# Layer 1's query, key and value projections from high and low parts, with the query weights earlier in the weight stream

## What was changed

For layer 1 alone, `uq` and `ukv` leave DIRECT. The nope part of the query weights becomes four pieces, the key/value weights two; the normed latents `cqT` and `ckvT` get high and low parts as well, in parts of `hx`. The rotary columns stay full float32. The two query items move ahead of the six modulation items of the latents in STREAM; their slots count as free by `pieces_used`, which TensorE raises by four behind the rotary matmuls. ScalarE and VectorE split the query weights beside the in projection; ScalarE splits the key/value weights ahead of copying the queries out of PSUM, VectorE ahead of the rotary queries. Some semaphores of other places are merged.

```diff
-DIRECT = ("cache", "uq", "ukv", "pool", "ada")
+DIRECT = {(kind, l) for kind in ("cache", "uq", "ukv", "pool", "ada") for l in range(DEPTH)} - {("uq", 1), ("ukv", 1)}
...
         latents = ada("latents", l)
-        out += latents[:-2] + [("uq", l, 0), ("uq", l, 1)] + latents[-2:] + [("pool", l, 0), ("ukv", l, 0)]
+        query = [("uq", l, 0), ("uq", l, 1)]
+        out += (query + latents if l else latents[:-2] + query + latents[-2:]) + [("pool", l, 0), ("ukv", l, 0)]
...
@@ free: when SyncE may overwrite a slot
             if kind == "ada":
                 eng.wait_ge(ada_used, ADA_ITEMS * l + j + 1)
-            elif kind in DIRECT:
-                eng.wait_ge(direct_used, 4 * l + DIRECT_USED[kind, j])
+            elif (kind, l) in DIRECT:
+                eng.wait_ge(direct_used, DIRECT_USED[kind, l, j])
+            elif kind == "uq":
+                eng.wait_ge(pieces_used, PIECE0[n + 1])
             else:
                 eng.wait_ge(low_ready, PIECE0[n + 1])
...
@@ ScalarE, mixer
-                upto(min(end("in", l, IN_LAST[l]) + AHEAD, within("in", l, IN_LAST[l])))
+                upto(end("uq", l, 1) if l else min(end("in", l, IN_LAST[l]) + AHEAD, within("in", l, IN_LAST[l])))
...
                 if l:
                     take_rows(4)
-                act.wait_ge(direct_used, 4 * l + DIRECT_USED["uq", 0])
+                    for m in range(KQ):
+                        act.wait_ge(qkvn_ready, 1 + m + 1)
+                        A(query_part(m, 0), cqT[:, m, :], ACT.Copy).then_inc(ch_ready, 1)
+                    act.wait_ge(qkvn_ready, 1 + KQ + 1)
+                    A(ckv_parts[:, 0, :, :], ckvT, ACT.Copy).then_inc(ch_ready, 1)
+                    upto(end("ukv", l, 0))
+                    act.wait_ge(pieces_used, end("uq", l, 1))
+                else:
+                    act.wait_ge(direct_used, DIRECT_USED["uq", l, 0])
                 A(qT[:, 0:2, :], ps[:, 4, :], ACT.Copy)
                 A(qT[:, 2:4, :], ps[:, 5, :], ACT.Copy)
                 A(qpe, ps[:, 3, :], ACT.Copy).then_inc(qraw_ready, 1)
...
@@ VectorE, mixer
+                if l:
+                    dve.wait_ge(qkvn_ready, 1 + KQ)
+                    for m in range(KQ):
+                        dve.wait_ge(ch_ready, m + 1)
+                        V.tensor_tensor(query_part(m, 1), cqT[:, m, :], query_part(m, 0), ALU.subtract).then_inc(cl_ready, 1)
...
+                if l:
+                    dve.wait_ge(qkvn_ready, 1 + KQ + 1)
+                    dve.wait_ge(ch_ready, KQ + 1)
+                    V.tensor_tensor(ckv_parts[:, 1, :, :], ckvT, ckv_parts[:, 0, :, :], ALU.subtract).then_inc(cl_ready, 1)
+                    upto(end("ukv", l, 0))
 
                 dve.wait_ge(qpe_rot_done, l + 1)
...
@@ TensorE
+            def by_parts(out, stationary, moving, start, stop):
+                for n, (i, j) in enumerate(((0, 0), (0, 1), (1, 0))):
+                    last = mm(out, stationary[i], moving[j], start=start and n == 0, stop=stop and n == 2, skip_group_check=True)
+                return last
+
+            def queries_by_parts(l):
+                def nope(k, h):
+                    hi, lo = piece(first("uq", l, 0) + (k if k < 2 else 2 + h // 2), PIECE // NOPE)
+                    return hi[:, h if k < 2 else h % 2, :], lo[:, h if k < 2 else h % 2, :]
+                for h in range(NH):
+                    for k in range(KQ):
+                        pe.wait_ge(cl_ready, k + 1)
+                        last = by_parts(half_bank(4 + h // 2, h % 2), nope(k, h), (query_part(k, 0), query_part(k, 1)), k == 0 and h % 2 == 0, k == KQ - 1)
+                pe.wait_ge(qkvn_ready, 1 + KQ + 1)
+
+            def rotary(l, wq):
...
+                if l:
+                    last.then_inc(pieces_used, 4)
+                else:
+                    last.then_inc(direct_used, 1)
...
@@ TensorE, mixer, keys
-                    last = direct(ps[:, b, 0:3 * 128], [w[:, k, h * 256:h * 256 + NOPE] for k in range(KK)], ckvT)
+                    if l:
+                        nope = slice(h * 256, h * 256 + NOPE)
+                        for k, (hi, lo) in enumerate(parts):
+                            last = by_parts(ps[:, b, 0:3 * 128], (hi[:, 0, nope], lo[:, 0, nope]), (ckv_parts[:, 0, k, :], ckv_parts[:, 1, k, :]), k == 0, k == KK - 1)
+                    else:
+                        last = direct(ps[:, b, 0:3 * 128], [w[:, k, h * 256:h * 256 + NOPE] for k in range(KK)], ckvT)
```

More of the change, by code:

```diff
@@ L264 @@
 MOE0 = -(-N0 // SLOTS) * SLOTS
-PIECE0 = [2 * sum(x[0] not in DIRECT for x in STREAM[:n]) for n in range(N0 + 1)]
+PIECE0 = [2 * sum(x[:2] not in DIRECT for x in STREAM[:n]) for n in range(N0 + 1)]
 MP0 = PIECE0[N0]
@@ L287 @@
     ARRIVED.append(_count[_n % SLOTS])
-DIRECT_USED = {("cache", 0): 1, ("uq", 0): 2, ("uq", 1): 2, ("pool", 0): 3, ("ukv", 0): 4}
+DIRECT_USED = {("cache", 0, 0): 1, ("uq", 0, 0): 2, ("uq", 0, 1): 2, ("pool", 0, 0): 3, ("ukv", 0, 0): 4, ("cache", 1, 0): 5, ("pool", 1, 0): 6}
 def expert_items():
@@ L514, in program, with query_part @@
         Yt = cst[:, C_CNT:C_CNT + 512]
+        ckv_parts = hx[:, 0:3, :, :].rearrange("p a s n -> p (a s n)").rearrange("p (s m t) -> p s m t", s=2, m=KK)
+        def query_part(m, part):
+            return hx[:, NH + m, part, :]
         gate = xT[:, :, :].rearrange("p k t -> p (k t)").rearrange("p (b d) -> p b d", b=2)
@@ L523, in program @@
         cleared, router_ready = sem("cleared"), sem("router_ready")
-        lgT_ready, lg_turned = sem("lgT_ready"), sem("lg_turned")
+        routing_ready, lg_turned = sem("routing_ready"), sem("lg_turned")
         vecT_done, vecT_ready, ident_in = sem("vecT_done"), sem("vecT_ready"), sem("ident_in")
@@ L539, in program @@
         rtqk_ready, qkvn_ready, kpe_ready = (sem(x) for x in ("rtqk_ready", "qkvn_ready", "kpe_ready"))
+        ch_ready, cl_ready = sem("ch_ready"), sem("cl_ready")
         qraw_ready, qpe_rot_done, qpe_ready = (sem(x) for x in ("qraw_ready", "qpe_rot_done", "qpe_ready"))
@@ L543, in program @@
         pool_ready, pooledh_ready, pooledl_ready = (sem(x) for x in ("pool_ready", "pooledh_ready", "pooledl_ready"))
-        kv_outT_done, kv_out_ready, stored = (sem(x) for x in ("kv_outT_done", "kv_out_ready", "stored"))
+        kv_outT_done, stored = sem("kv_outT_done"), sem("stored")
         fsg_ready, fh_ready, fxh_ready, fx_ready, ffn_done = (sem(x) for x in ("fsg_ready", "fh_ready", "fxh_ready", "fx_ready", "ffn_done"))
-        h2T_done, h2_ready, logits_done, sel_ready, rank_done = (sem(x) for x in ("h2T_done", "h2_ready", "logits_done", "sel_ready", "rank_done"))
+        h2T_done, h2_ready, logits_done, rank_done = (sem(x) for x in ("h2T_done", "h2_ready", "logits_done", "rank_done"))
         e1_ready, top2_ready = sem("e1_ready"), sem("top2_ready")
@@ L592, in shape_of @@
                 return KD, IN_COLS[j][1] - IN_COLS[j][0]
-            return {"ada": (1, ADA_COLS), "out": (KD, 256), "gate": (KD, FC), "up": (KD, FC), "down": (FC // 128, D)}[kind]
+            if kind == "uq":
+                return (2, 1)[j], NH * (NOPE + ROPE)
+            return {"ukv": (KK, NH * (NOPE + VD)), "ada": (1, ADA_COLS), "out": (KD, 256), "gate": (KD, FC), "up": (KD, FC), "down": (FC // 128, D)}[kind]
         def raw_piece(n, half):
@@ L603, in raw_piece @@
                 return a[:, :, half * 256:(half + 1) * 256]
-            if kind == "down":
+            if kind == "uq":
+                a = a.rearrange("p k (h n) -> p k h n", h=NH)[:, :, :, 0:NOPE]
+                return a[:, half, :, :] if j == 0 else a[:, 0, half * 2:half * 2 + 2, :]
+            if kind in ("down", "ukv"):
                 return a[:, half * k // 2:(half + 1) * k // 2, :]
@@ L953, in mixer @@
                     take_rows(1)
-                act.wait_ge(direct_used, 4 * l + DIRECT_USED["pool", 0])
+                act.wait_ge(direct_used, DIRECT_USED["pool", l, 0])
                 for g in range(NG):
@@ L963, in mixer @@
                 last.then_inc(k_ready, 1)
-                upto(min(PIECE0[ITEM["ukv", l, 0]] + SPLIT_AHEAD[l], within("ukv", l, 0)))
+                upto(min(first("out", l, 0) + SPLIT_AHEAD[l], within("ukv", l, 0)))
                 for h in range(NH):
@@ L976, in mixer @@
                 A(pT[:, 1, :], ps[:, TURNED_P[1], 0:3 * 128], ACT.Copy).then_inc(pT_low_ready, 1)
-                upto(PIECE0[ITEM["ukv", l, 0]] + 4)
+                upto(first("out", l, 0) + 4)
                 for i in range(2):
@@ L984, in mixer @@
                     act.wait_ge(stored, 32)
-                A(kv_out[:, :], ps[:, 2, 0:KL + ROPE], ACT.Copy).then_inc(kv_out_ready, 1)
-                act.wait_ge(kv_out_ready, l + 1)
+                step(A(kv_out[:, :], ps[:, 2, 0:KL + ROPE], ACT.Copy))
                 act.dma_start(new_ckv[0, l], kv_out[:, 0:KL]).then_inc(stored, 16)
@@ L1304, in take_cache @@
             def take_cache(l):
-                dve.wait_ge(direct_used, 4 * l + DIRECT_USED["cache", 0])
```

(72 more changed lines are left out.)

## The computation

```python
def mixer_inputs(h, w_in, q_norm_g, kv_norm_g, w_uq):
    proj = h @ w_in
    cq, ckv_raw, kpe, u = split(proj, [384, 640, 704])
    q = (rmsnorm(cq, q_norm_g) @ w_uq).reshape(b, s, 4, 128 + 64)
    ckv = rmsnorm(ckv_raw, kv_norm_g)
    return q[..., :128], q[..., 128:], ckv, kpe, u

def expand_kv(ckv, w_ukv):
    kv = (ckv @ w_ukv).reshape(b, s, 4, 128 + 128)
    return kv[..., :128], kv[..., 128:]
```

## The kernel as it stood

| what | value |
|---|---|
| median of 3 runs | 1331.56 us |
| the profiled execution, its own time | 1330.48 us |
| its span in the trace | 1328.7 us |
| PE busy | 1297.7 us (98%) |
| DVE busy | 593.2 us (45%) |
| ACT busy | 357.5 us (27%) |
| chain that ended last | PE 92%, DVE 4%, DMA 2% |
| granted TensorE clock | 0.997; tenths 9 in all 40 slices |
| DMA rate in the experts' slices | about 420 GB/s |
| ScalarE split of a piece of 128x1024 (L851) | 1038 ns, mean of 104 |
| VectorE split of the same (L1185) | 1202 ns, mean of 104 |
| ScalarE idle beside layer 1's in projection, then (before L944) | 8.63 us |
| VectorE idle there (before L1358) | 6.66 us |

### Profiler output for the unedited kernel

How to read it: one execution, slowest core, us unless ns; L and a number is a source line. 1 busy time by engine, 2 the same in 40 slices (tenths; PEclk the granted TensorE clock), 3 DMA queues, 4 the chain that set the end, 5 groups by cost and what they waited for, 6 DMA issues and landing times.

```text
span 1328.7 us, 28221 instructions
## 1 busy us (share of the span) xinstructions
PE 1297.7 (98%) x12158; PEld 840.7 (63%) x12158; DVE 593.2 (45%) x955; ACT 357.5 (27%) x586; POOL 131.3 (10%) x136
## 2 busy tenths in 40 slices
PE   6999999999999999999999999999999999999996
PEld 4758799998858533456666654545666654556542
DVE  5435755555544514803813732561380381373413
ACT  3334644443434400100700610010160060061001
POOL 0120000000030000000401310000140140131000
PEclk9999999999999999999999999999999999999999
DMA  9999986654693999999999999999999999999991
GB/s 349 361 339 328 359 297 192 192 197 146 259 311 129 421 383 422 384 397 402 421 419 417 420 420 417 420 375 395 408 421 418 419 421 418 417 421 419 417 396 43
DMA packets 113618, 471.41 MB, mean 355 GB/s; under 512 B 10123, under 2 KB 48821, under 8 KB 77654
## 3 DMA queue, kind: packets, MB, share of 16 engines
q1 hardware_dynamic: 111152, 463.80, 88.5%
q10 hardware_dynamic: 1766, 3.70, 0.7%
q0 software_dynamic: 576, 2.10, 0.4%
HBM read 465.43 MB, written 4.13 MB: 353 GB/s over the span
## 4 chain that ended last, share of the span: by engine, by line
PE 92%; DVE 4%; DMA 2%; issue 1%; ACT 1%; POOL 0%; SPq 0%; DVEq 0%; POOLq 0%; ACTq 0%
PE ps L2330 40%; PE ps L2376 18%; PE ps L1917 4%; PE ps L1918 4%; PE ps L1919 4%; PE ps L2345 3%; PE ps L1867 2%; PE ps L1965 2%; DMA token_rows<-y_rows,rti 1%; PE ps L2138 1%; PE ps L2139 1%; PE ps L2140 1%; PE ps L1930 1%; PE ps L1931 1%; PE ps L1932 1%; PE ps L2253 1%
## 5 line engine op out<-in xcount | busy, mean ns | idle before, releaser
L2330 PE MATMUL ps<-ering,xg 128*32 128x512 f32 (+1 forms) x6144 | 585.0, 539 | 1.9 <-DVE sq L1711 1.9
L2330 PEld LDWEIGHTS ps<-ering,xg 128*32 128x32 f32 x6144 | 317.3, 109 | 263.3 <-issue 158.7
L2376 PE MATMUL ps<-ering,eT 128*32 128x512 f32 x1176 | 243.4, 593 | 0.0
L2376 PE MATMUL ps<-wsum,eT 128*32 128x512 f32 x392 | 182.8, 594 | 0.0
L1711 DVE TENSOR_TENSOR sq<-sg,ps 128x512 f32<-128x512 f32 (+1 forms) x48 | 29.7, 619 | 329.3 <-PE ps L2330 245.7
L1121 ACT ACTIVATE sg<-ps 128x512 f32<-128x512 f32 (+1 forms) x48 | 26.1, 544 | 539.0 <-PE ps L2330 539.0
L812 POOL TENSOR_TENSOR sq<-ering 128x512 f32<-128x512 f32 x70 | 96.4, 1377 | 725.3 <-DMA ering<-in_moe_w_down 584.0
L1185 DVE TENSOR_TENSOR low<-ring,high 128x1024 fp32r<-128x1024 f32 (+1 forms) x104 | 122.6, 1202 | 71.5 <-ACT high L851 71.3
L2376 PEld LDWEIGHTS ps<-ering,eT 128*32 128x32 f32 x1176 | 94.4, 110 | 49.1 <-issue 31.7
L1917 PE MATMUL ps<-hx,high 128*128 128x256 f32 x432 | 119.8, 277 | 2.3 <-DVE hx L1239 2.3
L1919 PE MATMUL ps<-hx,low 128*128 128x256 f32 x432 | 119.5, 277 | 0.0
(11 more groups left out here) (295 smaller groups left out, 1622.5 us busy)
## 6 DMA issues: line engine op xcount, KB each, us to landing
ering<-in_moe_w_down SPq DMA_DIRECT2D x112, 1024.0 KB, 13.0
ering<-in_moe_w_gate SPq DMA_DIRECT2D x64, 1024.0 KB, 11.2
ering<-in_moe_w_up SPq DMA_DIRECT2D x64, 1024.0 KB, 13.2
ering<-in_moe_w_gate SPq DMA_DIRECT2D x64, 768.0 KB, 10.2
ering<-in_moe_w_up SPq DMA_DIRECT2D x64, 768.0 KB, 11.6
ring<-in_w_ada SPq DMA_DIRECT2D x40, 1024.0 KB, 7.7
ring<-in_ffn_w_gate SPq DMA_DIRECT2D x11, 1024.0 KB, 6.6
ring<-in_ffn_w_up SPq DMA_DIRECT2D x11, 1024.0 KB, 9.6
```

The lines of the kernel that those rows point to most:

```text
L2330: last = mm(ps[32 * c:32 * c + 32, bank, 0:width].rearrange("p (n r) -> p n r", r=64), xg[:, kk, at, 32 * g:32 * g + 32], w[t][:, c, :, :] ...
L2376: last = mm(ps[32 * group:32 * group + 32, bank, :], h, w, start=(n, x) in DOWN_BEGINS, stop=(n, x) in DOWN_ENDS, skip_group_check=True)
```

## Forecast, written ahead of the run

TensorE was taken as the limit in layer 1's mixer. L2043 8.1 us late, less 2.5 us from keys and values, leaves 5.6; about 1 us for pauses and clock gives 1338.0 us, range 1333.5 to 1342.5.

## Measured

Run time went up by 0.8%.

| | before | after |
|---|---|---|
| median | 1331.68 us (4 runs) | 1342.47 us (4 runs, 1341.48 to 1344.74) |
| ratio | | 1.008, 95% interval 1.0068 to 1.0092 |
| profiled execution, its own time; span | 1330.48; 1328.7 us | 1342.08; 1340.3 us |
| PE busy | 1297.7 us (98%) | 1300.9 us (97%) |

The account below looks back on a forecast made before the run.

Parts of the forecast that it names:

- The two links of the delay: Layer 1's mixer: loads wait for the rotary matmuls' end; ScalarE then splits before copying queries; L2043 starts 8.1 us late.
- the three terms of the sum: Layer 1's mixer: L2043 8.1 us late, keys and values giving back 2.5 us, about 1 us for a lower clock.
- The slot of the first query weights is freed only after the rotary matmuls, and three loads wait for it.: Weight stream, layer 1: last modulation item, pool and key/value weights issue only after rotary matmuls, near 376.4, landing near 384.
- ScalarE splits the late key/value weights ahead of copying the queries out, and the rotation waits.: Layer 1's mixer: two splits of about 1.04 us each precede the copy; L2043 starts near 388 instead of 379.80.
- About 1 us for a lower granted clock after the pauses.: TensorE in layer 1's mixer: after two pauses the granted clock may be lower, adding about 1 us.
- The parts save 3.8 us.: TensorE, layer 1: queries save about 1.3 us, keys go from 5.2 to about 4.0, values from 5.3 to about 4.0.
- little waits: Layer 1's queries: the activations' low parts come as the modulation rows beside them end, so hardly any waiting; no size given.
- The strongest way to the other side: Layer 1's loads issue earlier and arrive in time, leaving only the 3.8 us saving: 1327.8 us; faster was given 0.10.

## Review

### Why the prediction was right on the direction and short on the size

1338.0 us had been forecast, 6.4 us more than before, in a range that ended at 1342.5; the measured median of 1342.47 us lies 0.03 us inside it, and two of its four runs lie outside. The two links of the delay were right. That the result stayed inside the range is luck: the three terms of the sum, and one that had been put at nothing, were all off to the same side.

The main cause of the loss is the new place of the query weights in the weight stream. A ring of seven slots gives each load the slot of the item seven places earlier; with the query weights ahead of six modulation items, the last of those, and behind it in SyncE's order the pooling and the key/value weights, could be issued only when the rotary matmuls were done, from 379.3 us on instead of from 365.8 us. With the old order and everything else as changed, the kernel took 1332.46 us against 1342.47 us, 10.0 us less; with the new order in the kernel before and nothing else changed, it took 1338.13 us against 1331.42 us, 6.7 us more.

- *The slot of the first query weights is freed only after the rotary matmuls, and three loads wait for it.* Right, read off the list of items. The modulation item made TensorE pause 4.11 us; this is not added to the next point, since the copy of the queries ends later still.
- *ScalarE splits the late key/value weights ahead of copying the queries out, and the rotation waits.* Right: TensorE stood still for another 4.88 us here. With the copy put ahead of the split the kernel took 1336.56 us, 5.9 us less. The size was short: the rotation moved by 9.55 us against the in projection's end, not 8.1. The rotary matmuls ended 0.58 us sooner than before the change (13.97 instead of 14.55 us after the in projection), where the forecast had put them 1.6 us sooner (the saving counted for the queries gave 1.3 of that). And the first load was issued at 379.3 us and ScalarE could begin at 387.70 us, 8.4 us later, where 7.6 had been given: it took 0.9 us until SyncE had issued the key/value weights, behind two other loads, and then 7.49 us until they had landed, against 6.7 before the change. ScalarE's splits and copies took 0.4 us less than counted.
- *About 1 us for a lower granted clock after the pauses.* Mis-sized. The clock stood at 0.50 from 384.4 to about 396 us, and the stretch from the rotation to the keys took 4.79 us instead of 2.70. With matmuls of constants put into the pauses the clock stayed at 1.00 and that stretch took 2.51 us. So it cost 2.1 to 2.3 us. The Trainium skill ("TensorE: Matmul & The Clock Gate", What's actually happening) has two levels, 1.2 GHz after idling and 2.4 GHz when busy; this trace agrees, with 0.50 and 1.00 and hardly anything between them in stretches that lie wholly on one side.
- *The parts save 3.8 us.* This is the step that failed most. Queries 1.3, keys 1.2 and values 1.3 us had been counted; the timelines show 0.46 (5.38 to 4.92), 0.29 (5.16 to 4.87) and 1.02 us (5.24 to 4.22), 1.8 in all. The matmuls themselves were nearly as fast as forecast: a query product takes 0.35 us where 0.34 had been counted, a key product 0.53 where it was 0.50. But it had been said that little waits, and the queries wait for the low parts of their activations (their first products start 0.43 and 0.76 us apart instead of 0.35); the keys wait, ahead of their last head, for VectorE's low parts of the pooled columns, which came early enough for the slower keys before (0.86 us to the next product instead of 0.53). The splits of the query weights did stay out of the way, as forecast: ahead of the norm sums ScalarE was still idle for 7.40 us and VectorE for 5.21. TensorE in the changed kernel, the third query product and the last head of the keys:

```profile
372.76 0.50 PE L2008 MATMUL ps<-hx,high 128*128 128x256 f32 x2 [0.18 <-DVE hx L1401]
...
399.72 0.62 PE L2008 MATMUL ps<-hx,high 128*128 128x384 f32 x2 [0.17 <-DVE hx L1421]
```

- *Nothing had been counted for VectorE's copies ahead of the scores.* Of the 1.8 us another 1.03 go there: TensorE waits 1.19 us for the scores, where it waited 0.16 us before, because VectorE makes two splits of 1.2 us between its three copies of the values and is now the slower chain. In the kernel with the old order and less pooling, the wait was 1.18 us, and with those two splits put behind the copies and nothing else changed it was gone. TensorE before the change, then VectorE in the changed kernel (L1432 are the copies, L1207 the splits):

```profile
394.12 1.55 PE L2078 MATMUL ps<-hid,arena 128*128 128x128 f32 x8 [0.16 <-issue]
```

```profile
402.46 0.69 DVE L1432 COPY hid<-ps 128x512 f32<-128x512 f32 x1 [2.80 <-PE ps L2008]
403.69 1.23 DVE L1207 TENSOR_TENSOR low<-ring,high 128x1024 fp32r<-128x1024 f32 x1 [0.54 <-ACT high L866]
404.83 0.68 DVE L1432 COPY hid<-ps 128x512 f32<-128x512 f32 x1
405.43 1.22 DVE L1207 TENSOR_TENSOR low<-ring,high 128x1024 fp32r<-128x1024 f32 x1
406.57 0.68 DVE L1432 COPY hid<-ps 128x512 f32<-128x512 f32 x1
```

The sum over the stage in measured terms: 9.55 (rotation) + 2.09 (clock) - 0.29 (keys) - 1.02 (values) + 1.03 (copies ahead of the scores) = 11.36 us, which is how much later the scores start after the in projection; the medians differ by 10.8 us. The forecast's own sum was 8.1 + 1 - 2.5 = 6.6 us, rounded to 1338.0 us. The 4.8 us between the two sums are 1.45 us in the rotation, 1.1 in the clock, 1.2 in keys and values and 1.03 ahead of the scores.

The strongest way to the other side had been that the loads arrive in time and only the 3.8 us remain, 1327.8 us. With the order put back they did arrive in time, and the kernel took 1332.46 us: no gain (ratio 1.0006, interval 0.9996 to 1.0015). That has a cause of its own, which the changed kernel hides: the key/value weights then come early, VectorE's subtractions fall on GpSimd's pooling, and TensorE waits 2.08 us for GpSimd. With GpSimd's products by the window counts left out as well, that wait was gone and the keys started 2.0 us sooner. With both hindrances removed, the wait for GpSimd and the splits between the copies, the scores started 2.1 us sooner than before the change, and not 3.8. For the whole kernel no such saving was measured: the two kernels without the products by the window counts route their tokens differently and run through more expert work.

### What to carry to other kernels

In a ring of slots, moving an item forward also changes which item inherits its slot: before moving one, count the ring's length ahead, and ask when the new heir is needed and when the moved item is really released. Work that waits for a transfer must not stand, in an engine's fixed order, ahead of work that is ready and that another engine waits for. A saving in the busy time of the limiting engine counts only after each helper's chain beside it (splits, copies, pooling) has been laid against the shortened time.

### What the runs showed of the hardware

**VectorE and GpSimd hinder each other.** Two GpSimd subtractions of 128x128 took 0.87 to 0.88 us alone, 2.71 us beside VectorE's two subtractions of 128x1024, both operands in SBUF, in the kernel with the old order, and 1.86 us beside them with the products by the window counts left out. VectorE's pair took 2.63 and 2.84 us in these two kernels, and 2.36 us in those where GpSimd was idle beside it. The Trainium skill ("GPSIMD Engine Reference", Specifications) names contention with VectorE instructions that have two SBUF inputs; the runs agree.

**Matmul spacing has two values at one granted clock.** Matmuls of 256 columns in the in projection of layer 1 start 114 ns apart in the trace before and 118 ns apart after, through unchanged code and with a granted clock of 1.00 in both. Its 240 matmuls took 27.28 us before (336.18 to 363.46) and 28.34 after (336.99 to 365.33). It does not go with the change: with the new order alone, all else as before, they took 28.34 us, and in one variant of the changed kernel 27.29. In all, six of the eight traces have 28.34 or 28.35 us and two have 27.3. The out projection then had it the other way round, 118 before and 113 after. The first matmul of the in projection and the first behind it, before and after:

```profile
336.18 0.36 PE L1917 MATMUL ps<-hx,high 128*128 128x256 f32 x1 [0.95 <-DVE hx L1239]
...
363.46 0.95 PE L2011 MATMUL ps<-ones,arena 128*128 128x1 f32 x8
```

```profile
336.99 0.35 PE L1953 MATMUL ps<-hx,high 128*128 128x256 f32 x1 [0.96 <-DVE hx L1261]
...
365.33 0.95 PE L2080 MATMUL ps<-ones,arena 128*128 128x1 f32 x8
```

Over the stage this is 1 us and moves every later start, which is why stages were compared from the in projection's end. What sets the value was not looked into; nor is it shown that both values come equally often in both kernels, so it stays open whether this has a part in the 1 us between the medians of the kernel before (1331.42 us) and of the changed one with the old order (1332.46 us).
